# A decoder trunk on one core: rounded products in the gated unit, the router on four column groups, and another order of the steps before the experts

**Trace summary.** How to read it: one execution, slowest core, us unless ns; L and a number is a source line. 1 busy time by engine, 2 the same in 40 slices (tenths; PEclk the granted TensorE clock), 3 DMA queues, 4 the chain that set the end, 5 groups by cost and what they waited for, 6 DMA issues and landing times.

```text
span 1814.7 us, 24242 instructions
## 1 busy us (share of the span) xinstructions
PE 1634.4 (90%) x9531; PEld 1203.1 (66%) x9531; DVE 981.0 (54%) x1032; ACT 760.7 (42%) x684; POOL 225.0 (12%) x170
## 2 busy tenths in 40 slices
PE   6799788887999999787966999999999999999994
PEld 4577555664777677655745777777777777777773
DVE  1572274442000000453124888888788888878887
ACT  1342113211111100302114767777767677677773
POOL 0002142003992000100001000000000000000020
PEclk7899888998999999777986999999999999999997
DMA  9437574229634234154436899999999999999993
GB/s 264 144 111 267 186 232 163 70 81 350 242 103 139 88 118 142 49 187 147 148 116 230 290 388 347 356 375 332 365 323 383 318 381 341 371 357 345 379 324 106
DMA packets 241286, 438.08 MB, mean 241 GB/s; under 512 B 18869, under 2 KB 163014, under 8 KB 240968
## 3 DMA queue, kind: packets, MB, share of 16 engines
q1 hardware_dynamic: 224278, 404.71, 63.2%
q10 hardware_dynamic: 14226, 20.22, 3.2%
q0 software_dynamic: 2720, 12.26, 2.0%
HBM read 411.13 MB, written 26.02 MB: 241 GB/s over the span
## 4 chain that ended last, share of the span: by engine, by line
issue 44%; PE 42%; DVE 5%; DMA 5%; ACT 1%; POOL 1%; SPq 0%; POOLq 0%; DVEq 0%; ACTq 0%
PE PS L777 11%; PE PS L802 5%; PE PS L568 4%; PE PS L926 4%; DMA ring<-in_ada_w 3%; PE PS L605 2%; PE PS L761 2%; DVE arena L1402 2%; PE PS L520 2%; PE PS L681 2%; PE PS L551 1%; PE PS L650 1%; PE PS L532 1%; PE PS L845 1%; PE PS L665 1%
## 5 line engine op out<-in xcount | busy, mean ns | idle before, releaser
L1010 PE MATMUL PS<-exact 128*112 128x512 f32 (+1 forms) x3360 | 759.8, 384 | 28.2 <-DVE exact L1402 28.2
L1010 PEld LDWEIGHTS PS<-exact 128*112 128x112 f32 x3360 | 563.6, 176 | 206.6 <-DVE exact L1402 39.2
L1402 DVE TENSOR_TENSOR exact<-arena,exact 128x2048 fp32r<-128x2048 f32 (+1 forms) x160 | 346.6, 2182 | 75.9 <-ACT exact L1328 74.9
L1328 ACT ACTIVATE exact<-arena 128x2048 fp32r<-128x2048 f32 (+1 forms) x160 | 292.4, 1833 | 131.9 <-PE PS L1010 131.9
L1402 DVE TENSOR_TENSOR exact<-ring,exact 128x2048 fp32r<-128x2048 f32 (+3 forms) x128 | 255.7, 2009 | 67.0 <-ACT exact L1328 66.8
L1328 ACT ACTIVATE exact<-ring 128x2048 fp32r<-128x2048 f32 (+2 forms) x128 | 216.6, 1706 | 58.6 <-PE PS L1010 58.5
L777 PE MATMUL PS<-xh,ring 128*128 128x320 f32 x704 | 192.4, 437 | 9.8 <-DVE xh L1426 9.8
L777 PEld LDWEIGHTS PS<-xh,ring 128*128 128x128 f32 x704 | 135.2, 192 | 67.0 <-DVE xh L1426 10.3
L1402 DVE TENSOR_TENSOR arena<-arena 128x512 f32<-128x512 f32 (+10 forms) x155 | 101.1, 689 | 42.2 <-PE PS L734 19.1
L1955 POOL TENSOR_TENSOR exact<-ring,exact 128x256 fp32r<-128x256 f32 x8 | 20.6, 2581 | 726.8 <-ACT exact L1328 726.8
L1402 DVE TENSOR_TENSOR arena<-work,PS 128x320 f32 x22 | 10.7, 488 | 182.3 <-PE PS L777 182.3
(11 more groups left out here) (240 smaller groups left out, 1341.1 us busy)
## 6 DMA issues: line engine op xcount, KB each, us to landing
arena<-in_moe_w_in SPq DMA_DIRECT2D x80, 1024.0 KB, 7.1
ring<-in_ada_w SPq DMA_DIRECT2D x48, 1024.0 KB, 7.0
ring<-in_moe_w_in SPq DMA_DIRECT2D x48, 1024.0 KB, 7.2
arena<-in_moe_w_out SPq DMA_DIRECT2D x48, 1024.0 KB, 7.4
ring<-in_moe_w_out SPq DMA_DIRECT2D x32, 1024.0 KB, 7.6
arena<-in_moe_w_in SPq DMA_DIRECT2D x32, 768.0 KB, 6.1
ring<-in_moe_w_in SPq DMA_DIRECT2D x32, 768.0 KB, 4.7
ring<-in_ffn_w_in SPq DMA_DIRECT2D x22, 1024.0 KB, 7.0
```

The costliest lines, as they stand in the source:

```text
L1010: last = pe.matmul(out, a[x], w[y], start=first and m == 0, stop=end and m == 2)
L1328: A(wparts[0][:, j % HRING, 0:n], eslab(j)[:, 0:n], ACT.Copy).then_inc(sem("rounded"), 1)
L1402: return V.tensor_tensor(out, a, b, op)
```

**Starting point.**

- time, median of 3 runs (lowest to highest): 1811.0 us (1810.44 to 1814.11)
- the profiled execution's own time, its span: 1816.6 us, 1814.7 us
- TensorE (PE) busy in the span: 1634.4 us, 90%
- VectorE (DVE) busy: 981.0 us, 54%
- ScalarE (ACT) busy: 760.7 us, 42%
- mean granted TensorE clock: 0.934 of full speed

**Task.**

```python
z = jax.nn.gelu(y).astype(h.dtype)                       # end of the state-space mixer
za, zb = jnp.split(z @ w_glu, 2, axis=-1)                # w_glu: 1024 x 2048
x = x + g1 * (za * jax.nn.sigmoid(zb))
h = _rmsnorm(x, norm_w[layer, 1]) * (1.0 + sc2) + sh2

logits = h @ w_router + b_router                         # w_router: 1024 x 8
vals, idx = lax.top_k(logits, 2)
probs = jax.nn.softmax(vals, axis=-1)
gates = jnp.sum(jax.nn.one_hot(idx, 8) * probs[..., None], axis=-2)
for e in range(8):
    out = out + gates[..., e:e + 1] * _swiglu(h, w_in[e], w_out[e])   # 1024 x 5632, 2816 x 1024
```

**Modification.**

- Gated unit: z and each slab are split into a rounded part and a rest, and each float32 product becomes three rounded ones. One slab is multiplied at a time, the sigmoid's half first. The ring slot is freed by VectorE once the rest is made. The tile of activations is declared as fp32r over the same memory, and two sets of four PSUM banks alternate.
- Router: the weights are the stationary side (32 columns, four column groups side by side, 320 tokens moving). ScalarE copies the four partial sums and a product with a fold matrix adds them and turns them to tokens; it stands behind the second of six groups of transposes.
- The count of passes and the gates (with the wait for the exponential) stand behind the pick of the first expert's tokens. The products that find the slots stand after four of the six groups of transposes of x, no longer behind all of them and the gate's.
- Before the first expert, ScalarE and VectorE round the gathered rows after one slab and not after two.
- Some semaphores are merged.

```diff
-        xh = sb("xh", [P, 2 * KT * T])
+        with nc.sbuf_tensor("xh", [P, 2 * KT * T], F32) as xh:
+            pass
+        xr = sb("xr", [P, 2 * KT * T], F32R)
...
-        wr = sb("wr", [P, KT, NE])
+        wrow = sb("wr", [P, KT * NE + MC])
+        wr = wrow[:, 0:KT * NE].rearrange("p (k e) -> p k e", k=KT)
...
+        zparts = [exact[:, x0:x0 + KT * T].rearrange("p (k t) -> p k t", k=KT), xr[:, KT * T:].rearrange("p (k t) -> p k t", k=KT)]
...
-            with sp.Fori(0, 2) as i:
-                for j in range(4):
-                    put(s_glu + j, gw[:, :, bass.ds(i * 512 + (j % 2) * D + (j // 2) * 256, 256)], more=i * 4)
+            for j in range(8):
+                at = (1 - j % 2) * D + (j // 2) * 256
+                put(s_glu + j, gw[:, :, at:at + 256])
...
             pe.wait_ge(sem("z_ready"), KT)
-            with pe.Fori(0, 2) as i:
-                for pr in range(2):
-                    n = s_glu + 2 * pr
-                    arrived(n, i)
-                    arrived(n + 1, i)
-                    for sub in range(2):
-                        pe.wait_ge(sem("glu_credit"), i * 4 + pr * 2 + sub + 1)
-                        for m in (1, 0):
-                            for k in range(KT):
-                                last = pe.matmul(PS[:, 2 * sub + m, 0:T],
-                                                 ring[:, (n + m) % RING, k * 256 + sub * P:k * 256 + sub * P + P],
-                                                 hT[:, k, :], start=(k == 0), stop=(k == KT - 1))
-                                if sub == 0 and m == 1 and k == 0:
-                                    last.then_inc(slab_credit, 2)
-                            last.then_inc(sem("glu_b_psum" if m else "glu_a_psum"), 1)
+            pe.wait_ge(sem("fout_ready"), 1)
+            for j in range(8):
+                pair, m = j // 2, 1 - j % 2
+                pe.wait_ge(sem("glu_rounded"), j + 1)
+                for sub in range(2):
+                    if pair >= 2:
+                        pe.wait_ge(sem("glu_credit"), 2 * (pair - 1) + sub + 1)
+                    out = PS[:, 4 * (pair % 2) + 2 * sub + m, 0:T]
+                    for x, (w, z) in enumerate(((0, 0), (0, 1), (1, 0))):
+                        if x == 1 and j == 0 and sub == 0:
+                            pe.wait_ge(sem("z_rest"), KT)
+                        if x == 2 and sub == 0:
+                            pe.wait_ge(sem("glu_rest"), j + 1)
+                        for k in range(KT):
+                            at = k * 256 + sub * P
+                            last = pe.matmul(out, wparts[w][:, j % HRING, at:at + P], zparts[z][:, k, :],
+                                             start=(x == 0 and k == 0), stop=(x == 2 and k == KT - 1))
+                    last.then_inc(sem("glu_b_psum" if m else "glu_a_psum"), 1)
...
-            for i in range(TT):
-                n = TOK[i]
-                for k in range(KT):
-                    pe.matmul(PS[0:n, 4, 16 * i:16 * i + NE], hT[:, k, i * P:i * P + n], wr[:, k, :],
-                              start=(k == 0), stop=False)
-                last = pe.matmul(PS[0:n, 4, 16 * i:16 * i + NE], const[0:1, C_ONE:C_ONE + n], br[:],
-                                 start=False, stop=True)
+            for k in range(KT):
+                c = MC * (k % 4)
+                last = pe.matmul(PS[c:c + MC, 4, 0:T], wrow[:, k * NE:k * NE + MC], hT[:, k, :],
+                                 start=(k < 4), stop=(k >= 4))
             last.then_inc(sem("router_psum"), 1)
...
+                    if g == 2:
+                        pe.wait_ge(sem("parts_read"), 1)
+                        for m in range(TT):
+                            n = TOK[m]
+                            pe.matmul(PS[0:n, 5, 16 * m:16 * m + NE], acts[:, 0, m * P:m * P + n], const[:, C_FOLD:C_FOLD + NE],
+                                      start=True, stop=False)
+                            last = pe.matmul(PS[0:n, 5, 16 * m:16 * m + NE], const[0:1, C_ONE:C_ONE + n], br[:],
+                                             start=False, stop=True)
+                        last.then_inc(sem("router_psum"), 1)
...
-            pe.wait_ge(sem("htok_read"), 6)
-            g = 0
-            for i in range(TT):
-                for half in range(2):
-                    for k in range(4):
-                        last = turn(PS[0:TOK[i], (0, 1, 2, 3, 6, 7)[g], k * P:(k + 1) * P],
-                                    xT[:, half * 4 + k, i * P:i * P + TOK[i]], P)
-                    g += 1
-            last.then_inc(sem("xtok_psum"), 1)
...
+            pe.wait_ge(sem("htok_read"), 6)
+            g = 0
+            for i in range(TT):
+                if i == 2:
+                    find(0, 5)
+                for half in range(2):
+                    for k in range(4):
+                        last = turn(PS[0:TOK[i], (0, 1, 2, 3, 6, 7)[g], k * P:(k + 1) * P],
+                                    xT[:, half * 4 + k, i * P:i * P + TOK[i]], P)
+                    last.then_inc(sem("xtok_psum"), 1)
...
-            find(0, 5)
...
-                    A(hT[:, k, :], hT[:, k, :], ACT.Gelu_apprx_tanh).then_inc(sem("z_ready"), 1)
+                    step(A(hT[:, k, :], hT[:, k, :], ACT.Gelu_apprx_tanh))
+            def z_rounded(s):
+                for k in range(2 * s, 2 * s + 2):
+                    A(zparts[0][:, k, :], hT[:, k, :], ACT.Copy).then_inc(sem("z_ready"), 1)
+            def glu_round(j):
+                n = s_glu + j
+                act.wait_ge(slab_in[n % RING], (n // RING + 1) * 16)
+                if j >= HRING:
+                    act.wait_ge(sem("glu_b_psum" if (j - HRING) % 2 == 0 else "glu_a_psum"), (j - HRING) // 2 * 2 + 2)
+                A(wparts[0][:, j % HRING, :], ring[:, n % RING, :], ACT.Copy).then_inc(sem("glu_rounded"), 1)
...
+            act.wait_ge(sem("xs_ready"), 4)
+            for s in range(3):
+                z_rounded(s)
+            for j in range(HRING - 1):
+                glu_round(j)
             act.wait_ge(sem("fin_psum"), 1)
             A(fout[0:GP, 0:2, :], PS[0:GP, 6, 0:2 * P].rearrange("p (a n) -> p a n", a=2), ACT.Copy)
             A(fout[:, 2:6, :], PS[:, 7, :].rearrange("p (a n) -> p a n", a=4), ACT.Copy).then_inc(sem("fout_ready"), 1)
             gelus(3)
-            with act.Fori(0, 4) as i:
-                for c in range(2):
-                    act.wait_ge(sem("glu_b_psum"), i * 2 + c + 1)
-                    A(acts[:, c, :], PS[:, 2 * c + 1, 0:T], ACT.Sigmoid).then_inc(sem("sigmoid_ready"), 1)
+            z_rounded(3)
+            glu_round(HRING - 1)
+            for j in range(8):
+                if j % 2 == 0:
+                    for sub in range(2):
+                        dt = j + sub
+                        act.wait_ge(sem("glu_b_psum"), dt + 1)
+                        if dt >= 2:
+                            act.wait_ge(sem("glu_credit"), 2 + dt - 1)
+                        A(acts[:, sub, :], PS[:, 4 * (j // 2 % 2) + 2 * sub + 1, 0:T], ACT.Sigmoid).then_inc(sem("sigmoid_ready"), 1)
+                if j + HRING < 8:
+                    glu_round(j + HRING)
             norm()
+            act.wait_ge(sem("router_psum"), 1)
+            A(acts[:, 0, :], PS[:, 4, 0:T], ACT.Copy).then_inc(sem("parts_read"), 1)
...
                 round_slab(ps * NE, 0)
+                gathered(ps * NE)
                 round_slab(ps * NE, 1)
-                gathered(ps * NE)
                 round_slab(ps * NE, 2)
...
+            def z_rests(s):
+                for k in range(2 * s, 2 * s + 2):
+                    dve.wait_ge(sem("z_ready"), k + 1)
+                    tt(zparts[1][:, k, :], hT[:, k, :], f32(zparts[0][:, k, :]), ALU.subtract).then_inc(sem("z_rest"), 1)
+            def glu_rest(j):
+                dve.wait_ge(sem("glu_rounded"), j + 1)
+                tt(wparts[1][:, j % HRING, :], ring[:, (s_glu + j) % RING, :], f32(wparts[0][:, j % HRING, :]), ALU.subtract)\
+                    .then_inc(sem("glu_rest"), 1)
+                dve.wait_ge(sem("glu_rest"), j + 1)
+                dve.sem_inc(slab_credit, 1 if j else 2)
+            for s in range(3):
+                z_rests(s)
             y_out(3)
+            glu_rest(0)
+            z_rests(3)
+            for j in range(1, HRING):
+                glu_rest(j)
             dve.sem_inc(sem("glu_credit"), 2)
-            for dt in range(KT):
-                dve.wait_ge(sem("glu_a_psum"), dt + 1)
-                dve.wait_ge(sem("sigmoid_ready"), dt + 1)
-                if dt:
-                    dve.wait_ge(sem("glu_credit"), 2 + dt)
-                step(tt(gated[:], acts[:, dt % 2, :], PS[:, 2 * (dt % 2), 0:T], ALU.mult))
-                residual(gated[:], dt, layer_mod(1, 2), sem("glu_credit"))
+            for j in range(8):
+                if j + HRING < 8:
+                    glu_rest(j + HRING)
+                if j % 2 == 0:
+                    continue
```

(98 more changed lines are left out.)

**Predicted.** The prediction took the kernel around the change as bound by one thread: TensorE in the gated unit, then a chain of short steps. It summed 15 - 1 + 3 + 5 = 22 us to 1789 us, range 1782 to 1798.

**After the run.** Faster: a run takes 1.0% less time than it did.

| | before | after |
|---|---|---|
| time, median (lowest to highest) | 1812.27 us (1810.44 to 1814.11, 4 runs) | 1792.01 us (1789.54 to 1800.24, 4 runs) |
| span of the profiled execution | 1814.7 us | 1792.3 us |
| mean granted clock in it | 0.934 | 0.935 |

The ratio is 0.9896, with a 95% interval from 0.9860 to 0.9932: about 19 us faster (12 to 25), where 22 were forecast. The two medians lie 20.3 us apart, and the two profiled executions 22.4.

The account below looks back on a forecast made before the run.

Parts of the forecast that it names:

- the 15 us: Gated unit: 128 float32 products become 384 rounded ones, taking 56 us where 70.85 us were spent, 15 us less.
- 146 ns for 320 columns: Gated unit: cost of one rounded product, interpolated from the experts' products of 512 columns (102.2 us for 407) and 256 (116 ns).
- The rival that a load of about 190 ns would set the pace: Gated unit bound by weight loads takes 73 us; with late slabs holding ScalarE 12 us, time near 1817 us; slower held at 0.02.
- The late start: Before the gated unit: most first splitting by ScalarE and VectorE fits before the last GELU; 1 us charged.
- The router: From the router's first product to the first copy: 10.2 us before, about 7 needed after, 3 us less.
- The order of the steps: Between choice and gather: gates later and slot products between transposes of x save 5 to 6 us; 5 entered the sum.
- the early split of the gathered rows: Before the first expert product: rounding gathered rows earlier only keeps ScalarE from giving back the slots' saving; no gain of its own.
- The expert stage only moved: Expert stage behind the first expert product: TensorE-bound, should only move; no saving counted.

**Why the prediction was right, and which terms of it were not.**

1789 us were forecast, in a range from 1782 to 1798, and 1792.01 were measured; that the kernel would be faster, held at 0.95, came true with the whole interval. The mechanism was the forecast one. The terms were less right than their sum.

**The main cause.** The kernel became about 19 us faster mainly because the gated unit's 128 float32 products of 320 columns became 384 rounded ones. TensorE spent 70.85 us on them before and 56.60 us after. With this part of the change alone the kernel took 1797.57 us beside 1811.16, a ratio of 0.9922 (0.9892 to 0.9952). With one float32 product put back in the new staging, they took 69.19 us again, at full clock throughout. The 70.85 us held a stretch at a lower clock (0.79, 0.50 and 0.85 in its first three windows of 2 us), which accounts for the other 1.7. So at one clock the kind of product is worth 12.6 us, and of all the terms the 15 us missed by the most.

**What a rounded product costs.** The forecast took 146 ns for 320 columns, interpolated from the experts' products of 512 and of 256 columns, and 147.4 were measured (56.60 us over 384). The two rows that it named don't give 146: 102.2 us over 407 are 251 ns, and between those and 116 lie 150 ns for 320 columns, or 57.5 us for the unit. The 251 hold stretches at half clock; a burst of 39 such products at full clock took 9.18 us, 235 ns each, which leads to 146. With 256 columns moved the same number of products took 45.92 us, 119.6 ns each. So the price follows the moving columns, and the weight load of 128 columns hides behind them. The rival that a load of about 190 ns would set the pace, read off the mean duration of the load records, is out: overlapping records are longer than the distance between them. The Trainium skill, page "FP8 and Floating Point Precision", section "TensorE Precision Notes", says that a true float32 product is four passes through the array, while reduced precision reads the value cut to 22 bits. The trace agrees with that order of prices: at full clock 541 ns for one float32 product and 147.4 for one rounded, 3.7 times less, so 442 for three.

**The late start.** 1 us was charged. Counted from ScalarE's copy ahead of the last GELUs, the first product came 1.84 us later before and 2.35 us after, so 0.5 us late; with the gated unit changed alone it was 2.34. That the two traces start these products 0.88 us apart agrees with the charge by luck, as this start lay anywhere between 849.85 and 864.39 us in eight traces. The splitting of the first two slabs and of six of the eight tiles of z fitted into ScalarE's wait ahead of the last GELUs.

**The router.** 3 us were forecast (against 10.2 us before, where the rows give 10.33), and from its first product to the first copy of the logits it took 5.89 us and not 10.33, so 4.4 less. With 256 columns moved in the gated unit the same router ran at half clock throughout, as before the change, and took 6.78 us: 3.5 less by its instructions alone, and the other 0.9 came from a clock that returned earlier. That part is luck.

**The order of the steps: the second term that was mis-sized.** The forecast had 5 to 6 us for moving the gates and the slots' products, and said that the early split of the gathered rows only kept ScalarE from giving that back. The gather was indeed issued 6.5 us earlier after the logits (11.21 us and not 17.71). But from its issue to the first expert product it took 13.97 us and not 10.96. Net 3.5 us. The reason is that the copies of x and of the residual's gate, 6 us of alternating work on TensorE and ScalarE, had been done before the gather was issued, and now ran after it. TensorE waited for the gather's landing before and waits for ScalarE's copy of the gate after. With the first slab split ahead of that, TensorE's last wait fell from 6.64 to 1.37 us, so the chain of ScalarE and VectorE had ended last. The early split of the gathered rows was no side matter either: without it the first expert product came 5.0 us later, 18.95 us behind the issue of the gather, more than the whole net gain of the new order.

**A new wait.** The slots are known 9.51 us after the logits and not 16.65, 7.1 us earlier. The gather could use 6.5 of them, as its releaser is now the store of the rows. That store landed 7.9 us after its issue and not 4.7. The likely reason is that it fell into the loads of the experts' slabs (DMA share 1.03 in that window); where it was issued later behind them it took 4.7 us (the gated unit changed alone) and 5.2 us (one float32 product put back).

**The sum.** In the two traces the stretches add up to 22.4 us, beside 22 forecast. This closeness is partly luck, as three pieces of the 22.4 are the clock: the 1.7 us in the gated unit, the 0.9 in the router, and the 0.9 of the norm, where the same 16 records took 7.01 us before, at 0.50, 0.50 and 0.73 in windows of 2.5 us, and 6.12 after, at 0.72, 0.60 and 1.00. Term by term, at one clock where a trace allows it, the change is worth 12.6 for the products, less 0.5 for the start, 3.5 for the router and 3.5 for the order. Together that is an estimate of 19.1 us, where 15 - 1 + 3 + 5 were forecast, and it agrees with the timed 19. The order's 3.5 may still hold some of the clock. The expert stage only moved, as said: 825.67 and 825.46 us.

**What stays open.** The timed gain of the router and the order alone was 3 us (a ratio of 0.9981, 0.9959 to 1.0002), while its stretch was 8.4 us shorter in the one trace of each. The clock explains a part. In two of the kernels with the new router the same instructions ran at half clock throughout, and from the end of the gated unit to the first expert product lay 54.9 us and not 50.9. Against the 59.8 of before that is a gain of 4.9 us, inside the timed interval, where 8.8 is not. The start of the gated unit varies too, by 14.5 us over eight traces, behind code that is nearly the same in all of them. Lower clock at the start of the gated unit stood in both traces with the old unit and in two of the six with the new one, so that the new unit may also meet it less often. How often each kernel meets the slow clock, and what moves that start, was not measured. So the gated unit's gain is shown by time (14 us, 9 to 20) and by trace (12.6 at one clock), and the 5 to 9 us of the rest by trace only.

**What to carry to other kernels.**

Where TensorE is busy without a gap on float32 products, three rounded products of split operands cost 82% of one (442 ns against 541 at 320 columns, both at full clock), as long as the splitting hides: here 4.2 us of ScalarE and VectorE for a slab against 7.1 us of TensorE. When a step is moved ahead of others on the way to a transfer, lay out what the others do after it: they still have to be done, and the chain that ended second now ends last. In a stretch of short steps between two dense stages, judge by events in the trace and not by one time, and compare the granted clock of each stretch first. It moved this one by 4 us, and gave 1.7 of the 14.25 us that the dense stage seemed to save.

**What the runs showed of the hardware.**

The granted clock falls to half (1.2 of 2.4 GHz) in the norm, where TensorE does nothing for 9.9 us, and the instructions behind it do not fix when it returns. At the same instructions it was back about 5 us after the router's first product in four kernels, the changed one among them, and it was still at half after the first 20 us, TensorE busy in all of them, in two others. The Trainium skill, page "TensorE: Matmul & The Clock Gate", section "What's actually happening", says that the window which decides is free-running and doesn't reset when a kernel starts. The two outcomes for one piece of code fit that; no run here shows the window's phase. The gated unit met it as well, behind 2 to 3 us in which TensorE did nothing. Its rounded products took 58.2 and 58.1 us and not 56.6 in the two kernels where the clock of the first two windows of 2 us was 0.72 and 0.50 (0.71 and 0.50 in the other), and its float32 products 70.85 and 70.82 us and not 69.19 where it was 0.79 and 0.50 (0.50 and 0.66 in the other).

The issue of the indirect DMA lasted 3.02 us on GpSimd in the kernel with the first slab split early, beside a VectorE subtraction of two operands in SBUF, and 1.01 us in the changed kernel with VectorE idle or in small steps. The Trainium skill, page "GPSIMD Engine Reference", section "1. Specifications", names that sharing: GpSimd's ways into SBUF are shared with VectorE when an instruction reads two inputs there. That one instance fits, and so does a gather of other rows late in the changed kernel, whose issue took 5.25 us beside three such subtractions. But seven others in the changed kernel do not fit. In the expert loop the gathers are issued beside the same subtraction and take 0.93 to 0.99 us, as here:

```profile
1116.67 2.34 DVE L1444 TENSOR_TENSOR exact<-ring,exact 128x2048 fp32r<-128x2048 f32 x1 [0.74 <-ACT exact L1370]
1116.69 0.94 POOL L2102 DMA_INDIRECT arena<-h_tokens,slot_tok  x1
```

There VectorE's subtraction took 2.34 us and not 2.28 to 2.29. What made the issue three times as long in the other kernel stays open.
